# A hybrid decoder trunk: V of a key tile two halves later, a new order of the prologue with K ahead of the context's end, and squares added over chunks by VectorE and GpSimd

**Trace summary.** The page is one execution under the profiler, slowest core; times in us unless marked ns, Lnnn a source line. Parts: engine busy times, 40 slices in busy tenths (PEclk is TensorE's granted clock), DMA queues, the critical chain, the costliest instruction groups (busy, mean ns, idle before and its releaser), DMA issues.

```text
span 610.1 us, 11406 instructions; the slowest of 8 cores (602.7 to 610.1 us)
## 1 busy us (share of the span) xinstructions
PE 575.2 (94%) x4276; PEld 546.5 (90%) x4276; DVE 381.0 (62%) x668; ACT 316.7 (52%) x594; POOL 290.9 (48%) x315
## 2 busy tenths in 40 slices
PE   6999987899999997999999899998999999999995
PEld 5999976789898987899898797998999999999994
DVE  2565553485757575785766897676767676554442
ACT  5644446354445455565535674464766666544430
POOL 3137332442323243646554558573988988700000
PEclk8897898799999999999999997998999999999997
DMA  6828826433434341503203312563677656225501
GB/s 170 251 90 213 232 62 168 147 103 88 122 91 117 84 125 70 125 15 105 71 19 87 139 36 80 162 212 135 218 256 228 218 172 198 104 90 194 191 3 69
DMA packets 37190, 80.21 MB, mean 131 GB/s; under 512 B 6800, under 2 KB 15376, under 8 KB 37008
## 3 DMA queue, kind: packets, MB, share of 16 engines
q1 hardware_dynamic: 37136, 79.49, 43.7%
HBM read 68.45 MB, written 1.05 MB: 114 GB/s over the span
## 4 chain that ended last, share of the span: by engine, by line
PE 58%; issue 15%; POOL 11%; ACT 5%; DMA 5%; DVE 4%; SPq 1%; POOLq 0%; DVEq 0%; ACTq 0%
PE proj L197 8%; PE proj L199 8%; PE proj L198 8%; POOL gate L779 6%; PE turned L197 6%; PE turned L198 6%; PE turned L199 6%; PE z L197 3%; PE z L198 3%; PE z L199 3%; PE misc L1737 2%; DMA x_raw<-in_x_first 2%; PE z L1781 1%; DVE x_lo L1602 1%; PE z L1775 1%
## 5 line engine op out<-in xcount | busy, mean ns | idle before, releaser
L897 POOL TENSOR_TENSOR up_lo<-up_raw,up_hi 128x1024 fp32r<-128x1024 f32 x28 | 68.2, 2447 | 20.5 <-ACT up_hi L1170 20.3
L197 PE MATMUL proj<-x_hi,wk_hi 128*128 128x256 f32 x256 | 76.1, 297 | 1.6 <-POOL x_lo L743 1.6
L198 PE MATMUL proj<-x_lo,wk_hi 128*128 128x256 f32 x256 | 74.0, 289 | 0.0
L199 PE MATMUL proj<-x_hi,wk_lo 128*128 128x256 f32 x256 | 74.0, 289 | 0.0
L743 POOL TENSOR_TENSOR x_lo<-x_raw,x_hi 128x512 fp32r<-128x512 f32 x36 | 47.6, 1327 | 41.3 <-ACT x_hi L944 41.3
L755 POOL TENSOR_TENSOR k_tmp<-k_tmp 128x512 fp32r<-128x512 f32 x16 | 20.7, 1292 | 69.3 <-ACT k_tmp L972 69.3
L197 PEld LDWEIGHTS proj<-x_hi,wk_hi 128*128 128x128 f32 x256 | 50.7, 198 | 2.0 <-issue 1.8
L198 PEld LDWEIGHTS proj<-x_lo,wk_hi 128*128 128x128 f32 x256 | 50.8, 199 | 0.0
L199 PEld LDWEIGHTS proj<-x_hi,wk_lo 128*128 128x128 f32 x256 | 50.6, 198 | 0.0
L198 PE MATMUL turned<-g_lo,wd_hi 128*128 128x256 f32 x176 | 49.5, 282 | 0.0
L199 PE MATMUL turned<-g_hi,wd_lo 128*128 128x256 f32 x176 | 49.5, 281 | 0.0
(11 more groups left out here) (317 smaller groups left out, 1960.9 us busy)
## 6 DMA issues: line engine op xcount, KB each, us to landing
up_raw<-in_w_up SPq DMA_DIRECT2D x30, 512.0 KB, 5.0
wd_raw<-in_w_down SPq DMA_DIRECT2D x16, 704.0 KB, 5.1
w_raw<-in_w_first SPq DMA_DIRECT2D x36, 256.0 KB, 5.4
x_raw<-in_x_tiles SPq DMA_DIRECT2D x32, 256.0 KB, 2.9
k_t<-k_tmp SPq DMA_DIRECT2D x64, 128.0 KB, 2.4
x_tok<-in_x_tokens SPq DMA_DIRECT2D x14, 512.0 KB, 3.6
up_raw_more<-in_w_up SPq DMA_DIRECT2D x14, 512.0 KB, 4.7
wo_raw<-in_w_o SPq DMA_DIRECT2D x8, 512.0 KB, 3.8
```

What stands on the lines that cost most here:

```text
L197: pe.matmul(out, sh, mh, start=first and i == 0, stop=False)
L198: pe.matmul(out, sh, ml, start=False, stop=False)
L199: mm = pe.matmul(out, sl, mh, start=False, stop=last and i == n - 1)
L897: pool.tensor_tensor(m["up_lo"][:, i % 4], up_raw(i).rearrange("p (k f) -> p k f", k=KD), m["up_hi"][:, i % 4].bitcast(F32), ALU.subtract) ...
```

**Timings so far.**

- time, median of 3 runs: 614.06 us (613.58 to 614.41)
- the profiled execution's own time: 611.85 us
- its span, slowest core (core 2): 610.1 us
- spans of the 8 cores: 602.7 to 610.1 us
- median span and granted clock, cores 0 to 3: 606.6 us, 0.969
- median span and granted clock, cores 4 to 7: 605.0 us, 0.967
- busy: TensorE: 575.2 us (94%)
- busy: VectorE: 381.0 us (62%)
- busy: ScalarE: 316.7 us (52%)
- busy: GpSimd: 290.9 us (48%)
- first scores of the loop: at 95.0 us
- last key tile: about 340 to 366 us

**Task.**

```python
def rmsnorm(x, g):
    return x * lax.rsqrt(jnp.mean(x * x, axis=-1, keepdims=True) + EPS) * g

def reference(x, ...):                      # x: (1, 2048, 1024) float32
    h = rmsnorm(x, norm1_g)
    proj = h @ w_in                         # columns: u, v (256 each), q, k, v (512 each), p (256)
    a_in, qkv, p_in = proj[..., :512], proj[..., 512:2048], proj[..., 2048:]
    y_a = chunked_sgu(a_in, ...)            # gated mixing inside 128-token chunks
    y_b = stick_breaking_attention(q, k, v) # 8 heads of 64, every query against all earlier keys
    y_c = causal_pool_mixer(p_in, ...)      # windows 2, 4, 8, 16
    y = per_head_rmsnorm(concat([y_a, y_b, y_c]))
    x = x + y @ w_o
    x = x + conv_gated_ffn(rmsnorm(x, norm2_g), ...)
    return rmsnorm(x, final_g)

def _stick_breaking_block(qb, k, v, q_start):
    z = qb @ k.T * HEAD_DIM ** -0.5
    log_1m = where(mask, log_sigmoid(-z), 0)
    tail = cumsum(log_1m, reverse=True) - log_1m
    att = where(mask, exp(log_sigmoid(z) + tail), 0)
    return att @ v
```

**Change tried.** The squares of the three tiles that TensorE sums are added over their 8 chunks first: GpSimd does it for the own tokens, between its low parts, and VectorE for the other two (three adds of 128 x 2 chunks and one of the two chunks that are left). `sum_x` then has one matmul for each group of columns in place of eight. The prologue's order on all engines and of its loads becomes: own tokens, key tile 7, weights of K, tokens of the context, weights of V. TensorE does the context's first job, the K jobs of tile 7, the context's second job, and the first V job of tile 7. Tile 7's second V job becomes two halves in the loop's first unit, and every later half moves back by two (`BEHIND = 6`), so that the last two halves fall in tile 0's units, which had none. The loads and high and low parts of x for a tile go one or two units later; the factors of tile 6 are transposed in unit 2 in place of unit 1; the window sums of P go from the prologue to units 0 and 1. SP and ScalarE follow the same order; `place_of` gives a tile's place in it. The four jobs of tile 7 all use the two `proj` banks.

```diff
-SQ_TILES = (X_OWN, X_PREV, NT - 1)
+SQ_TILES = (X_OWN, NT - 1, X_PREV)
...
 def half_jobs(n):
     T, s = step_in_tile(n)
-    if not T:
+    if T is None:
         return []
-    some = [[0, 1], [2, 3], [4, 5], [6], [7]][s] if T >= HALF else [s] if s < 8 else []
-    return [(4 * (NT - T) + a // 2, a % 2) for a in some]
+    behind = [[0, 1], [2, 3], [4, 5], [6], [7]][s] if T >= HALF else [s] if s < 8 else []
+    return [divmod(8 * (NT - 1 - T) + BEHIND + i, 2) for i in behind if T or i < 8 - BEHIND]
+
+
+def x_quarters(n):
+
+    T, s = step_in_tile(n)
+    if T is None or T < 2:
+        return []
+    q = s - (1 if T >= HALF else 2)
+    return [(T - 2, q)] if 0 <= q < XQ else []
+
+
...
+            def fold_own(q):
+
+                sq = m["xo_sq"]
+                pool.wait_ge(xsq_done, q + 1)
+                if q > 1:
+                    pool.wait_ge(sq_folded, q - 1)
+                pool.tensor_tensor(sq[:, 0:KQ], sq[:, 0:KQ], sq[:, q * KQ:(q + 1) * KQ], ALU.add).then_inc(sq_folded, 1)
+
+            def fold_last():
+
+                sq = m["xo_sq"]
+                pool.wait_ge(sq_folded, XQ - 1)
+                pool.tensor_tensor(sq[:, 0], sq[:, 0], sq[:, 1], ALU.add).then_inc(sq_folded, 1)
+
...
+            pool.memset(m["q_halo"][:].bitcast(F32), 0.0).then_inc(q_halo_zero, 1)
             for q in range(XQ):
                 low_x(X_OWN, q)
-            pool.memset(m["q_halo"][:].bitcast(F32), 0.0).then_inc(q_halo_zero, 1)
+                if q:
+                    fold_own(q)
+            fold_last()
             inverse_rms(X_OWN)
             for q in range(XQ):
-                low_x(X_PREV, q)
+                low_x(NT - 1, q)
+            inverse_rms(NT - 1)
+            low_x(X_PREV, 0)
+            low_x(X_PREV, 1)
+            low_k(0)
+            low_x(X_PREV, 2)
+            low_x(X_PREV, 3)
+            inverse_rms(X_PREV)
+            low_k(1)
             for q in range(XQ):
-                low_x(NT - 1, q)
-                if q == 1:
-                    add_windows()
-                    subtract_token()
-                    inverse_rms(X_PREV)
-            inverse_rms(NT - 1)
-            low_k(0)
-            low_x(NT - 2, 0)
-            low_k(1)
-            for q in range(1, XQ):
                 low_x(NT - 2, q)
...
+            def fold_squares(X):
+
+                sq, base = x_squares(X), XQ * place_of(X)
+                dve.wait_ge(xsq_done, base + XQ)
+                for q in range(1, XQ):
+                    if q > 1:
+                        dve.wait_ge(sq_folded, base + q - 1)
+                    dve.tensor_tensor(sq[:, 0:KQ], sq[:, 0:KQ], sq[:, q * KQ:(q + 1) * KQ], ALU.add).then_inc(sq_folded, 1)
+                dve.wait_ge(sq_folded, base + XQ - 1)
+                dve.tensor_tensor(sq[:, 0], sq[:, 0], sq[:, 1], ALU.add).then_inc(sq_folded, 1)
+
...
             spread_rms(X_OWN)
+            low_w(W_CTX)
+            low_w(W_CTX + 1)
+            dve.wait_ge(own_done, 1)
+            take("p", 0)
+            take("p", 1)
             for j in range(4):
                 scale_q(j)
-            low_w(W_CTX)
-            low_w(W_CTX + 1)
-            low_q(0)
-            low_q(1)
-            take("p", 0)
-            take("p", 1)
             take("u", 0)
             low_w(W_CTX + 2)
             low_w(W_CTX + 3)
+            low_q(0)
+            low_q(1)
+            fold_squares(NT - 1)
             take("u", 1)
+            low_w(W_K)
+            low_w(W_K + 1)
+            mean_rms(NT - 1)
+            low_w(W_K + 2)
+            spread_rms(NT - 1)
+            low_w(W_K + 3)
+            take("v", 0)
+            for w in range(W_K + 4, W_V):
+                low_w(w)
             dve.wait_ge(const_ready, 5)
             dve.wait_ge(const_zero, 3)
             for half in range(2):
@@ -1416,34 +1472,26 @@
                 for e in range(2):
                     dve.tensor_copy(m["comb"][rs, e, e * HD:(e + 1) * HD], ident[rs, rs]).then_inc(comb_ready, 1)
-            take("v", 0)
+            dve.wait_ge(q_halo_zero, 1)
+            dve.wait_ge(q_moved, 32)
+            for a in range(2):
+
+                dst = m["q_halo"][:].rearrange("p (h x) -> p h x", h=NHB)[:, :, a * HALO_ROWS:a * HALO_ROWS + NHALO].rearrange("p h (b t) -> p h b t", b=NBLK)
+                src = m["q_t"][:, :, a].rearrange("p h (b t) -> p h b t", b=NBLK)[:, :, :, 0:HALO]
+                dve.tensor_copy(dst, src.bitcast(F32)).then_inc(q_halo_ready, 1)
+            mark_queries(NT - 1)
+            scale_k(0)
+            fold_squares(X_PREV)
+            for w in range(W_V, W_V + 4):
+                low_w(w)
             mean_rms(X_PREV)
-            for w in range(W_K, W_K + 4):
-                low_w(w)
-            take("v", 1)
-            for w in range(W_K + 4, W_V):
-                low_w(w)
-            mean_rms(NT - 1)
-            low_w(W_V)
-            spread_rms(NT - 1)
-            for w in range(W_V + 1, W_V + 4):
-                low_w(w)
-            scale_k(0)
             low_w(W_V + 4)
             low_w(W_V + 5)
             scale_k(1)
             low_w(W_V + 6)
             low_w(W_V + 7)
-            dve.wait_ge(q_halo_zero, 1)
-            dve.wait_ge(q_moved, 32)
-            for a in range(2):
-
-                dst = m["q_halo"][:].rearrange("p (h x) -> p h x", h=NHB)[:, :, a * HALO_ROWS:a * HALO_ROWS + NHALO].rearrange("p h (b t) -> p h b t", b=NBLK)
-                src = m["q_t"][:, :, a].rearrange("p h (b t) -> p h b t", b=NBLK)[:, :, :, 0:HALO]
-                dve.tensor_copy(dst, src.bitcast(F32)).then_inc(q_halo_ready, 1)
-            mark_queries(NT - 1)
+            take("v", 1)
             low_v(2)
-            low_v(3)
...
             def free_proj(J):
-                if J in (4, 5):
-                    pe.wait_ge(k32_done, J - 3)
-                elif k_job(J - 2):
+                if k_job(J - 2):
                     pe.wait_ge(k32_done, k_job(J - 2)[1] + 1)
                 else:
                     pe.wait_ge(v_split, v_job(J - 2)[2] + 1)
-            def project(J, half):
+            def project(J, half, start=0, stop=KD):
                 T = NT - 1 - J // 4
                 xh, xl = x_high(T), x_low(T)
-                if half == 0:
+                if half == start == 0:
                     free_proj(J)
-                    pe.wait_ge(xlo_done, XQ * (X_OWN - T + 1))
+                    pe.wait_ge(xlo_done, XQ * (place_of(T) + 1))
                 if k_job(J):
                     cs = slice((2 * (J % 4) + half) * P, (2 * (J % 4) + half + 1) * P)
                     mm = split_products(pe, proj[J % 2][:, half * TW:(half + 1) * TW],
-                                        [(m["wk_hi"][:, k, cs], m["wk_lo"][:, k, cs], xh[:, k], xl[:, k]) for k in range(KD)])
+                                        [(m["wk_hi"][:, k, cs], m["wk_lo"][:, k, cs], xh[:, k], xl[:, k]) for k in range(start, stop)],
+                                        first=start == 0, last=stop == KD)
                 else:
                     b, kh = J % 4 - 2, KD // 2
                     ts = slice(b * P, (b + 1) * P)
+                    if T == NT - 1:
+                        pe.wait_ge(w_split, W_V + (half + 1) * kh)
                     mm = split_products(pe, proj[J % 2][:], [(xh[:, k, ts], xl[:, k, ts], m["wv_hi"][:, k], m["wv_lo"][:, k])
-                                                             for k in range(half * kh, (half + 1) * kh)], first=half == 0, last=half == 1)
-                if half == 1:
+                                                             for k in range(half * kh + start // 2, half * kh + stop // 2)],
+                                        first=half == start == 0, last=half == 1 and stop == KD)
+                if half == 1 and stop == KD:
                     mm.then_inc(job_done, 1)
...
             def sum_x(X):
@@ -1726,15 +1776,14 @@
                 if i:
                     pe.wait_ge(mean_done, i)
                     pe.wait_ge(own_done, 1)
-                pe.wait_ge(xsq_done, XQ * (i + 1))
+                pe.wait_ge(sq_folded, XQ * (i + 1))
                 sq = x_squares(X)
                 groups = [(slice(2 * b, 2 * b + 2), P, b * P) for b in range(BPT)]
                 if X == X_OWN:
                     groups = [(slice(2 * b, 2 * b + 2), P, b * PW + FRONT) for b in range(NBLK)]
                     groups += [(slice(4 + 2 * b, 6 + 2 * b), FRONT, b * PW) for b in range(NBLK)]
                 for cols, w, t0 in groups:
-                    for k in range(KD):
-                        mm = pe.matmul(misc[0:w, cols], sq[:, k, t0:t0 + w], ones[:], start=k == 0, stop=k == KD - 1)
+                    mm = pe.matmul(misc[0:w, cols], sq[:, 0, t0:t0 + w], ones[:], start=True, stop=True)
                 mm.then_inc(stat_done, 1)
...
                     if j:
-                        pe.wait_ge(xlo_done, XQ + k // KQ + 1)
+                        pe.wait_ge(xlo_done, 2 * XQ + k // KQ + 1)
```

(147 more changed lines are left out.)

50 lines of the change are left out of this document (18 added, 32 removed).

**After the run.** The kernel now needs 3.4% more time.

The changed kernel is slower. Its executions take 634.2 to 635.2 us against 613.1 to 614.4 us for the kernel before: a ratio of 1.034 (95% interval 1.032 to 1.036), or 21 us.

What follows compares the result with a forecast made beforehand. TensorE was taken to bound the stretch where the change acts; 11 - 1 + 3.5 + 1 + 1 - 2.5 = 13 us faster, the second 1 us for K before the context's end, gave 601 us, range 596 to 608 us.

Steps and rivals of the forecast that it cites:

- every later job slips by two halves: In the loop: a V job of 24 matmuls, 5.5 us, leaves the prologue and so arrives in the last key tile.
- The column sums leave TensorE, 11 us: Prologue: adding chunks beforehand leaves one eighth of 13.4 us of matmuls, about 2 us with their start; 11 us go.
- 1 us for the folds: Prologue: the chunk adds run on GpSimd and VectorE, which have idle time there; charged at 1 us.
- The 2.5 us that the forecast took off for waits of a shorter prologue: Prologue: feeding waits that a shorter prologue exposes, subtracted as 2.5 us.
- A V job leaves the prologue, 5.5 us: Prologue to last key tile: 5.5 us leave, at least 4.5 us come back, net gain 1 us.
- 4.5 us or more: Last key tile: TensorE has 3.05 us idle but VectorE is busy 25.76 of 26 us, so at least 4.5 us return.
- 1 us was forecast: Prologue and last key tile together: net gain of moving one V job, 1 us.
- The transposes a unit later, 3.5 us: Second key tile's factors, unit 1 to 2: covers most of the 4.7 us wait for their spread, 3.5 us.
- The way to slower: Prologue and last tile: TensorE waits for weights and key columns, V job adds 5.5 us; 617 us; slower had chance 0.06.

**Why the prediction was wrong.**

The forecast was 601 us, 13 us faster; the kernel took 635 us, 21 us slower.

**The step that failed: only the V job was followed through the shift.** The forecast noted that every later job slips by two halves and charged this only in the last key tile, where one V job of 5.5 us arrives. But K jobs slip as well, and K is what the next tile's scores wait for. Two K jobs of a tile go in series through one buffer, and from the first one's scaling by VectorE to the landing of the second one's copies 15.2 us pass. Before, this chain ended before TensorE had run out of the tile's other work (at the second border by an estimated 3.5 to 4.2 us, less than the 6.1 us of a unit), so the trace showed no wait for it. One unit later, and two in tiles 3 to 1, it ends 1.7 to 3.4 us too late at six borders, and 7.4 us at the first. These waits sum to 21.5 us on the slowest core, and behind those of the first two borders the granted clock is about 0.5 for five microseconds. The stretch from the first scores to those of the last tile grew from 240.6 to 262.3 us.

What shows it: with the shift undone and all the rest of the change kept, the kernel took 0.995 of the time before (0.990 to 1.000), and no wait for K was left. With the V job still moved, but the halves packed so that K's jobs end earlier, the kernel took 1.008 (1.005 to 1.011) in place of 1.034. So the shift costs 3.9% in all, 24 us, and the packing gives back 2.6% of it, 16 us. A first form of the packing, which left the first border as it was and three units of tiles 3 to 1 without a projection, gave nothing back (1.035): behind the first border its waits for K were gone too but for 1.2 us, but tiles 3 to 1 kept their 38 to 41 us, with short waits for VectorE in place of those for K. So in this kernel K had to be early and the projections had to stay spread. The other 1.3%, 8 us, are not fully taken apart. Some 2 us of them lie in the last tile and behind it (274.3 us against 272.4 with the shift undone), and 4.2 to 7.5 us a core are waits for K that the packing left, for the most part at the first two borders.

**The GpSimd work that moved into the loop was not priced.** The window sums went from the prologue to the loop's first units, and GpSimd's low part of K waited for them: ScalarE had the high part ready at 114.03 us, and GpSimd came to the low part at 119.07. With the sums back in the prologue the first tile took 35.5 us in place of 41.2, and the time was 1.027 of before in place of 1.034. This is a part of the same cause: with the shift undone the sums stay in the loop and the first tile still takes 35.6 us.

**"The column sums leave TensorE, 11 us": the work left, the time did not.** TensorE's sums fell from 13.4 to 2.7 us, as forecast. Measured on the kernel with the shift undone, the folds bring the first scores 4.5 us forward and the time by nothing that the runs resolve (0.995, 0.990 to 1.000, with folds; 0.996, 0.994 to 0.999, without); the medians of the spans differ by 3 to 4 us. The forecast counted 1 us for the folds, because VectorE and GpSimd had idle time. Idle time was the wrong question: the folds sit between the arrival of the last quarter and the sum. For the context's tokens VectorE's four adds run from 69.3 to 74.7 us, and TensorE stands in front of the sum for 8.2 us, against 3.0 us without the folds. The 2.5 us that the forecast took off for waits of a shorter prologue were too few: in front of the two sums whose squares VectorE adds TensorE waits 11.0 us. The timeline of the changed kernel, GpSimd's line and then VectorE's two (start, duration, for all operations of a line):

```profile
71.05 3.39 POOL L764 TENSOR_TENSOR x_lo<-x_raw,x_hi 128x512 fp32r<-128x512 f32 x2
...
69.26 4.06 DVE L1299 TENSOR_TENSOR xp_sq<-xp_sq 128x512 f32<-128x512 f32 x3 [2.65 <-ACT xp_sq L990]
73.35 1.37 DVE L1301 TENSOR_TENSOR xp_sq<-xp_sq 128x256 f32<-128x256 f32 x1
```

These adds took longer, too, than the same adds on the other tile, 5.4 us in place of 2.6 (the section on the hardware has it). The new order did not help by itself either: without folds its first scores come at 95.0 us, in the kernel before at 92.5.

**"A V job leaves the prologue, 5.5 us": 3.0 us of it are left.** From the context's column sum to the first scores it takes 20.1 us with the V job in the prologue and 17.1 us without it (medians over the cores). In the changed kernel TensorE has no more to do there and waits 2.7 us in front of the first scores: the last copy of K was issued at about 88.5 us and copies land 2.4 us later, the scores start at 91.2. So nearly half of the V job had been free filling in front of a chain. The first scores themselves come at 90.5 us with the job and at 90.6 without it, but that is the difference of two executions: the context's sum starts 2.8 us apart in them, though both kernels do the same up to there. What the job costs where it went, the last key tile, was forecast at 4.5 us or more; tile 0 to the end grew by 2.9 us. So the move as such came out even, where 1 us was forecast.

**"The transposes a unit later, 3.5 us": the wait went, the gain did not show.** The 4.7 us wait for tile 6's factors is gone, but the tile that it stood in grew by 6.5 us for K's sake.

**The way to slower was looked for in the wrong place.** It was named with 617 us, by loads that end last in the prologue and a V job in a full last tile. In the end the prologue still gained 1.9 us, and the last tile with all behind it lost 2.9 us.

A gain that was not forecast: tile 3 takes 37.3 us with the shift undone, 41.9 before, and TensorE's waits of 4.6 us for VectorE (`y_acc` behind `y_sb`) in it are gone. Without this tile the kernel with the shift undone would stand level with the one before: their median spans are 601.3 and 606.1 us. The change also splits a half around the second product with V there (a unit of one half and two heads' products). That this split makes the difference was not tried by itself.

**What to carry to other kernels.**

When a schedule moves by a slot, follow each kind of job that moves to its consumer, and compare the chain from the job's last matmul to the consumer (here two K jobs in series, 15 us) with the work that is left in front of it. No wait in the trace before means only that the chain ended in time, not by how much. Before moving work out of a stretch ask what ends last there: a job in front of a chain that ends later costs only what it is longer than the wait, and moving it out saves no more (here 3.0 of 5.5 us). And an engine with idle time takes over work for free only off the path: if the operation stands between a late input and its consumer, its whole length counts (here 5.4 us of adds, and a wait longer by 5.2 us).

**What the runs showed of the hardware that was not expected.**

**Some waits of TensorE were paid for again at a lower clock.** After the waits of 7.4 and 3.4 us at the first two borders the granted clock was 0.52 and 0.50, so 1.2 GHz, while TensorE was busy without a gap; the 16 matmuls of the halo scores took 3.62 us each time and 2.02 to 2.06 us at borders with waits of 1.7 to 1.8 us, where the clock was 1.00. At the two borders in between, with waits of 2.7 us, it was 0.61 and 0.66. With the K jobs packed early, the window behind a 2.3 us wait had a clock of 0.68, and the one behind a 1.5 us wait 1.00. The Trainium skill says of this clock in "TensorE: Matmul & The Clock Gate", Part 1, that "the default state is throttled, and activity releases the throttle". The traces agree, with 0.50 to 0.52 behind the two longest waits and 1.00 in the busy stretches.

**The same add takes more than twice as long beside GpSimd.** The four adds over tile 7's squares ran while GpSimd had nothing to do, those over the context's squares beside its low parts of K and of x. The timeline of VectorE for tile 7:

```profile
45.97 2.14 DVE L1299 TENSOR_TENSOR xk_sq<-xk_sq 128x512 f32<-128x512 f32 x3
48.14 0.42 DVE L1301 TENSOR_TENSOR xk_sq<-xk_sq 128x256 f32<-128x256 f32 x1
```

There the three adds took 2.14 us and the last 0.42; for the context they took 4.06 and 1.37 us, the slow ones of the three 1.64 to 1.65 us against 0.69. The Trainium skill has this in "SBUF — State Buffer", section "SBUF: two separate sides": a VectorE operation with two SBUF inputs and a GpSimd operation that reads SBUF take turns at a shared port pair, each for its whole length. The traces agree in that the same adds are slow only where GpSimd works beside them; that they waited for a port is not shown by a run of its own.
